# Eight filler matmuls per head-pair norm moved into the step of ScalarE's logarithms, with the tanhs ahead of them

## What was changed

`NORM_FILL = 8`. In every block that has fillers, the even shares of the steps are reckoned from a total that is 24 lower, and at step 3 of the second, third and fourth head pair 8 matmuls are added before that step's `pv` (up to block 4 also before its `qk`). The number after the last step is as before. On ScalarE, the tanhs of a step now come before `gn_ln` of that step.

```diff
--- before.py
+++ after.py
@@ -20,6 +20,7 @@
 NROW = 5
 TAIL = 60
 REST = 70
+NORM_FILL = 8
 N_CONST = 19
 
 IN_UNITS = [(0, 256), (256, 256), (512, 256), (768, 256), (1024, 256), (1280, 264),
@@ -574,18 +575,24 @@
                 total = 528 - TAIL if i > 0 else 0
                 if i == NB - 1:
                     total = 528 - TAIL - REST
+                extra = 0
+                if i > 0:
+                    total -= 3 * NORM_FILL
                 for s in range(len(steps)):
                     if 0 < s < len(steps) - 1 and i > EARLY:
                         qk(i, s + 1)
-                    fill(total * (2 * s + 1) // (2 * len(steps)), (i, s, 0))
+                    if i > 0 and s >= nkb and s % nkb == 3:
+                        extra += NORM_FILL
+                    fill(extra + total * (2 * s + 1) // (2 * len(steps)), (i, s, 0))
                     if 0 < s < len(steps) - 1 and i <= EARLY:
                         qk(i, s + 1)
                     pv(s)
-                    fill(total * (2 * s + 2) // (2 * len(steps)), (i, s, 1))
+                    fill(extra + total * (2 * s + 2) // (2 * len(steps)), (i, s, 1))
                     if s >= nkb and s % nkb == 2:
                         gn(s // nkb - 1)
                 last = len(steps)
                 if i > 0:
+                    total += 3 * NORM_FILL
                     fill(total + TAIL // 2, (i, last))
                 gn(3)
                 if i > 0:
@@ -858,11 +865,11 @@
                         exps(i, s)
                     if s >= nkb and s % nkb == 1:
                         ga_square(i, s // nkb - 1)
-                    if s >= nkb and s % nkb == 3:
-                        gn_ln(i, s // nkb - 1)
                     if s > 0:
                         tanhs((i, s - 1, 0))
                         tanhs((i, s - 1, 1))
+                    if s >= nkb and s % nkb == 3:
+                        gn_ln(i, s // nkb - 1)
                 tanhs((i, len(steps) - 1, 0))
                 tanhs((i, len(steps) - 1, 1))
                 ga_square(i, 3)
```

## The program it belongs to

```python
mod = silu(c) @ ada_w + ada_b                     # shifts, scales and gates of the three parts
h = modulate(rmsnorm(x, norm1_g), sh1, sc1)
x = x + 0.5 * g1 * (silu(h @ w_gate1) * (h @ w_up1)) @ w_down1
h = modulate(rmsnorm(x, norm2_g), sh2, sc2)
# mixer: q, k, v, forget logits, gates B and C, conv input from one projection
#   s = q.k / 8 + F[t] - F[s], causal; p = softmax(s); att = p @ v, per head
#   cv = B * short_conv(C * xc, conv_w)
#   y = concat(att, cv), RMSNorm over each group of 64, times group_norm_g
x = x + g2 * (y @ w_out)
h = modulate(rmsnorm(x, norm3_g), sh3, sc3)
x = x + 0.5 * g3 * (silu(h @ w_gate2) * (h @ w_up2)) @ w_down2
return rmsnorm(x, final_g)
```

## Where the time went without the edit

| | |
|---|---|
| median of 3 runs | 3186.76 us |
| lowest and highest run | 3042.94 and 3442.41 us |
| the profiled execution's own time | 3050.82 us |
| its span, slowest core (6) | 3049.2 us |
| spans of the 8 cores | 3029.4 to 3049.2 us |
| mean granted clock of TensorE, by core | 0.983 to 0.990 |
| TensorE busy | 2867.0 us |
| ScalarE busy | 1487.5 us |
| VectorE busy | 1127.3 us |

### One profiled run, no edit

One profiled execution on the slowest core, in us unless ns is written; L12 is line 12 of the kernel. 1 busy time (PEld: TensorE's weight loads), 2 busy tenths in 40 slices (PEclk: granted clock), 3 DMA queues, 4 the chain that ended last, 5 costly groups with the idle time before them and its releaser, 6 DMA issues.

```text
span 3049.2 us, 42677 instructions; the slowest of 8 cores (3029.4 to 3049.2 us)
## 1 busy us (share of the span) xinstructions
PE 2867.0 (94%) x13571; PEld 1246.6 (41%) x13840; DVE 1127.3 (37%) x1832; ACT 1487.5 (49%) x2483; POOL 179.9 (6%) x322
## 2 busy tenths in 40 slices
PE   4999999999999979999999999999999999999997
PEld 2444444444444434444343343343334333433343
DVE  4323544333432444353353343243225222511343
ACT  4112243232333454445546646655774776587631
POOL 1010211111101000000000000000000000000000
PEclk8999999999999989999999999999999999999998
DMA  9474678867855524363363263345226222522253
GB/s 254 98 149 136 179 156 180 192 162 169 178 137 134 167 96 127 117 198 120 99 197 106 89 189 112 89 131 153 83 71 193 94 80 82 176 64 61 84 179 117
DMA packets 109317, 411.44 MB, mean 135 GB/s; under 512 B 14192, under 2 KB 14192, under 8 KB 102384
## 3 DMA queue, kind: packets, MB, share of 16 engines
q1 hardware_dynamic: 85968, 294.37, 31.9%
q0 software_dynamic: 23136, 114.33, 17.1%
HBM read 404.99 MB, written 72.37 MB: 157 GB/s over the span
## 4 chain that ended last, share of the span: by engine, by line
PE 84%; ACT 5%; issue 4%; DMA 4%; DVE 2%; SPq 0%; POOL 0%; DVEq 0%; ACTq 0%; POOLq 0%
PE pb L511 19%; PE pb L360 17%; PE pb L523 10%; PE pb L380 9%; PE pb L557 8%; PE pb L433 5%; PE pb L494 5%; PE pb L604 4%; DMA wsl<-sin 3%; PE pb L466 2%; PE pb L454 2%; PE pb L348 2%; ACT pt L780 1%; PE pb L439 1%; DMA ada_early<-adae 1%
## 5 line engine op out<-in xcount | busy, mean ns | idle before, releaser
L780 ACT ACTIVATE pt<-pb,biasT 128x512 bf16<-128x512 f32 (+3 forms) x1152 | 684.4, 649 | 347.4 <-PE pb L433 229.4
L511 PE MATMUL pb<-hF,wsl 128*128 128x512 bf16 x2744 | 714.5, 381 | 11.3 <-DVE sg L1151 4.9
L511 PEld LDWEIGHTS pb<-hF,wsl 128*128 128x128 bf16 x2816 | 259.2, 98 | 327.4 <-issue 64.3
L724 ACT ACTIVATE sl<-pb 128x512 bf16<-128x512 f32 x176 | 104.5, 594 | 520.9 <-PE pb L360 517.9
L557 PE MATMUL pb<-pt,Vc 128*128 128x512 bf16 (+3 forms) x1124 | 326.8, 368 | 31.0 <-DVE osb L1177 14.2
L360 PE MATMUL pb<-hT,W1g 128*128 128x512 bf16 x1373 | 332.2, 380 | 12.8 <-ACT hT L700 11.0
L523 PE MATMUL pb<-actT,wsl 128*128 128x512 bf16 x1371 | 339.7, 380 | 2.3 <-issue 0.5
L360 PE MATMUL pb<-hT,W1u 128*128 128x512 bf16 x1385 | 332.2, 380 | 1.3
L1151 DVE SCALAR_TENSOR_TENSOR sg<-th,pb 128x512 bf16<-128x512 f32 x176 | 121.0, 687 | 549.1 <-ACT th L839 499.9
L380 PE MATMUL pb<-actT,wd 128*128 128x512 bf16 x1166 | 262.0, 381 | 4.2 <-DVE actT L993 2.9
L433 PE MATMUL pb<-qT,KT 64*128 64x512 bf16 (+3 forms) x1152 | 215.8, 371 | 31.8 <-ACT nt L766 22.4
(11 more groups left out here) (135 smaller groups left out, 2289.2 us busy)
## 6 DMA issues: line engine op xcount, KB each, us to landing
wsl<-sin SPq DMA_DIRECT2D x88, 512.0 KB, 4.8
wsl<-s2g SPq DMA_DIRECT2D x88, 512.0 KB, 3.9
wsl<-s2u SPq DMA_DIRECT2D x88, 512.0 KB, 3.7
ada_late<-ada POOLq DMA_DIRECT2D x96, 256.0 KB, 4.0
wsl<-s2d SPq DMA_DIRECT2D x64, 384.0 KB, 3.2
wsl<-s2d SPq DMA_DIRECT2D x64, 320.0 KB, 2.9
wd<-s1d SPq DMA_DIRECT2D x48, 384.0 KB, 16.5
wsl<-sout SPq DMA_DIRECT2D x32, 512.0 KB, 4.3
```

Source lines behind the costliest of these rows:

```text
L511: mm = e.matmul(ps[:], wv[:, kc, (fc % 2) * 128:(fc % 2 + 1) * 128], hF[:, kc, :], start=(kc == 0), stop=(kc == 7))
L780: e.activation(pt[(2 * s + half) % 6][:, n0:TB], ps[:, n0:TB], AF.Exp, bias=biasT[:, kb, h:h + 1], scale=0.125).then_inc(a_p, 1)
```

## Forecast, written ahead of the run

TensorE was taken to bound the kernel, busy 94% of the span. 21.7 us and perhaps 8, about 30 at most, less 8 gave 22 us gained: 3022 from 3043, stated as 3026 us, range 3003 to 3056.

## Timing with the edit

Faster: a run takes 1.0% less time than it did.

| | before | after |
|---|---|---|
| lowest run | 3039.65 us | 3007.50 us |
| median of all 6 runs | 3044.53 us | 3034.06 us |
| ratio of the undisturbed runs, 95% interval | | 0.9895 [0.9871, 0.9919] |
| profiled execution, slowest core | 3049.2 us | 3016.8 us |
| median span of a core at a granted clock of 0.982 or more | 3032.6 us (174 core spans) | 3002.2 us (37 core spans) |

By it the change gives 3032.6 - 3002.2 = 30.4 us.

A forecast was written before the change was run, and what follows sets the result against it.

The forecast's parts named there:

- The main step: Attention, blocks 1 to 7, 21 places: eight fillers ahead of the waiting score matmul cover its logarithm wait, 21.7 us.
- The second term: Value matmuls' wait for late exponentials, 12.2 us in the later blocks: perhaps 8 us of it to be had.
- The failed step: On ScalarE, tanhs put first delay the logarithms by 0.6 us at times; counted within the 8 us taken back.
- The rival way: Last blocks: thinner fill makes some 300 steps wait 0.1 us each, later logarithms hold scores; 35 us lost, 3058 us.

## Review

### Why the prediction was right, and which step of it was wrong

- **The main step held.** It said that three times per block TensorE stands idle under ScalarE's logarithms because the next score matmul needs the bank that the second one reads, 21.7 us in all in the blocks with fillers, and that eight feed-forward matmuls at that place cover it. Measured: the wait fell from 22.4 us to nothing on the slowest core and to at most 0.8 us on any core. With the eight put three steps later the kernel took what before takes (median core 3032.5 against 3032.6 us) and the wait was 23.5 us. The place is the cause, not the uneven fill.
- **The second term held for the most part.** About 8 us were expected from the value matmuls that wait for exponentials behind the logarithms. On core 7 they fell from 12.3 to 6.8 us, 5.5 us, and by 3.7 to 6.0 us on the others.
- **The failed step: the order of the tanhs.** The prediction booked it as a small cost only, since a tanh delays the logarithms by 0.6 us at times. That cost did not show: with the tanhs put ahead of the logarithms and nothing else changed, the score matmuls waited 22.3 us for the logarithms on core 5, against 22.2 us in before. In its place there is a large gain. This order alone gives 9.3 us (median core 3023.3 us): it takes away 3.8 us of waits for the product after the tanh, a stop of 3.0 us among them, 2.7 us of the score matmuls' waits for exponentials and an estimated 6 us of clock (3.0 us given up on the mean of four cores against 9.0). The moved fillers alone, with the tanhs still behind the logarithms, give 11.0 us (3021.6 us). Together they give 30.4, 10.1 more than the sum: the run of fillers needs a bank whose tanh, in the old order, waits behind four activations and a table load, so TensorE stopped for up to 4.4 us, and its waits for the product after the tanh were 19.5 us in all; with the tanhs ahead they are 7.2. Those 12.3 us of waits and an estimated 7 us of clock (11.5 us given up on the mean of four cores against 4.3) come to about the 19.4 us between the kernel with the fillers alone and after.
- **The size was short, and its nearness is in part luck.** 22 us were forecast: 30 at most, less 8 for thinner steps and late logarithms. 30.4 us were measured by the median core, 1.0%. The 8 us themselves were not far off: with the lump out of place, thinning the other steps cost 9.2 us (3032.5 against 3023.3 us). What the sum lacked is the gain from the order and from the clock, and that the total came out near the 30 us called the most to be had is in part chance.
- **The rival way did not come.** Each of some 300 thinner steps was feared to wait 0.1 us for exponentials. With the thinner steps and the lump out of place, the value matmuls waited 13.0 us for exponentials, against 13.4 us with even steps. The price of 9.2 us shows for a part in waits for the product after the tanh (5.2 against 1.1 us), the logarithms (23.5 against 22.3 us) and the copy of the attention output (14.8 against 13.8 us); the rest of it wasn't traced to rows.
- **Slips in the reckoning.** 3043 less 22 is 3021, not 3022, and 35 lost against 22 gained makes 3056, not 3058. A step loses up to three quarters of a matmul (24 over the 32 steps of block 1), not three fifths. The place read from the timeline lies in block 6, not in the last block. None of these moves the forecast by more than 2 us.

The main cause, then: after is faster because matmuls that were to be done anyway run while ScalarE does the group norm's logarithms, which takes away 22.4 us of TensorE's waits and, on the same core, 7.4 us of waits for exponentials behind them (5.5 of the value matmuls, 1.9 of the score matmuls), and because the tanhs that these matmuls depend on now come before the logarithms. Less 2.3 us of longer waits for the product after the tanh and 0.3 us for the copy of the attention output, that is 27.2 us; with the 4.7 us of clock that after gives up less than before in attention (4.3 against 9.0 on the mean of four cores) it comes to an estimated 31.9 us, near the 30.4 measured. The longest stop that is left in the attention of after is one of 4.3 us, in block 7, where the tanh's group closes within the eight fillers themselves, so that no order of the step before helps:

```profile
2668.16 1.28 ACT L846 ACT_TABLE_LOAD   x1
2669.45 0.60 ACT L846 ACTIVATE th<-pb 128x512 f32<-128x512 f32 x1
2670.15 0.69 DVE L1158 SCALAR_TENSOR_TENSOR sg<-th,pb 128x512 bf16<-128x512 f32 x1 [9.25 <-ACT th L846]
...
2670.99 0.59 PE L512 MATMUL pb<-hF,wsl 128*128 128x512 bf16 x1 [4.27 <-DVE sg L1158]
```

That is the timeline of after, core 3. With four fillers per place instead of eight no such stop is in the trace, though 7.9 us of the logarithm's wait stay, and the median core takes only 2.9 us more (3005.1 us), too little to tell the two apart for certain.

A tanh right after the group norm pays for a table load of 1.28 us, as the rows show, while the logarithms and the exponentials after them share one. The Trainium skill (ScalarE: Activation LUTs, "Table sets: the hidden batching unit") lists the sets of functions that are loaded together: one holds both the exponential and the logarithm, and another the exponential and the tanh. The trace agrees. The new order saves no load, though: the loads ahead of the tanhs are 30 and those ahead of the logarithms 28 in both kernels.

### What to carry to other kernels

Independent work should not be spread evenly over steps that are not even: find the steps in which the bounding engine waits, and put there as much as the idle time holds (here 1.55 us at the place looked at, and eight matmuls of 0.216 us, 1.7 us). The first half of them brought most of it: four per place gave 27.5 of the 30.4 us. Before making a run of such work longer, follow what it depends on in turn. If the engine that causes the wait must also free the work's buffers, its queue has to do that first; with the tanhs left behind the logarithms, the same eight fillers gave 11.0 us instead of 30.4.

### What the runs showed of the hardware that was not expected

- A single stop of TensorE of 3 to 4.4 us was followed by several us with a stretch at a granted clock of 0.5, that is 1.2 GHz. After the stop of 4.40 us, in the kernel with the moved fillers alone, the clock was 0.66 over the next 5 us, and 16 matmuls ran where 25 run at the full clock; after the one of 3.02 us in before (core 6, block 6) it was 0.54 over 5 us, with 14 matmuls. So one long stop cost more here than many short ones of the same sum. The kernel with four fillers has 13.7 to 15.4 us of value matmuls' waits for exponentials, none longer than 1.7 us, and gave up no clock from 1160 to 2880 us on any of the eight cores.
- Shorter idle time can come before such a dip too. In after, core 3, the clock fell in block 4 after waits of 1.48 and 0.22 us for the copy of the attention output, and six feed-forward matmuls took 2.77 us. In before, core 3, a group norm of block 7, with waits of 0.88, 0.90 and 0.20 us, came before a dip as well: 0.57 from 2747 to 2751 us. So covering such a place can give back clock besides the wait. Why at these places and not at other waits of that length stays open.
